# Expert weights of a MoE layer: seven places behind one request queue, or six behind two

## The chip, the cores and the metric

The kernel runs on one core of one Trainium2 chip. The core has TensorE (matrix products, PE in the profile), VectorE (DVE), ScalarE (ACT), GpSimd (POOL) and the sync engine (SP). SP and GpSimd both ask for transfers here; the same 16 DMA engines carry them between HBM and the on-chip memory. The metric is the device time of one execution in microseconds (us).

## What is computed

One decoder layer: attention and a matrix memory first, then a mixture of experts, of which this case touches the weights alone. In the reference's words, cut to what matters:

```python
topv, topi = lax.top_k(logits, 4)              # 320 tokens, 32 experts
gu = xb @ p['w_gu'][e] + p['b_gu'][e]          # w_gu: (32, 1024, 2048), float32
act = (up + 1.0) * gate * sigmoid(1.702 * gate)   # gate, up: clamped halves of gu
out += (act @ p['w_down'][e] + p['b_down'][e]) * weight   # w_down: (32, 1024, 1024)
```

Each expert has 8 MB of `w_gu` and 4 MB of `w_down`, all float32, 403 million bytes for 32 experts. Each is read from HBM once.

## The kernel before

After attention and routing, TensorE goes through a list of blocks. A block is one expert with up to 32 of its tokens, so an expert has one, two or three blocks, one after the other; the number of blocks is found by the routing while the kernel runs, and the engines read it from a table (`ints`). The first expert always stands first, and the expert with the fewest tokens last.

An expert's weights come as six units of 2 MB, each a transfer of 128 partition rows of 16 KB: four quarters of `w_gu` (units 0 to 3, here q0 to q3) and two down units of `w_down` (units 4 and 5, here d4 and d5). The tile `ring` has six places of one unit each, and each unit of an expert has its fixed place. All blocks of an expert read the same six places, so a place is free only when the expert's last block has read it; TensorE counts these readings in `unit_read[0..5]`.

TensorE's order within a block b (`expert_block`, L1060): bias rows, q0, q1, then `down` of block b-1 (d4, d5 of that block's expert, L1034), the routing weights, the gather of block b+1, q2, the sums of block b-1 (first half), q3, the sums (second half). The down product of a block thus runs inside the next block.

The order of requests is written out by hand on SP (`expert_weights`, L2318). For expert e it waits, unit by unit, until the last block of expert e-1 has read the place, and asks for units 0 to 4. Unit 5 doesn't go into its place directly: a further place, `landing` (L303, at the end of `region`), holds it. SP waits until GpSimd has emptied the landing (`piece_moved`), and then asks for unit 5 of the next expert, e+1 (`fill_landing`, L2314); only then the loop goes on to expert e+1. GpSimd's loop (L2250) waits until TensorE has read unit 5 of expert e-1 and until the landing is filled, and copies the unit in four pieces (`tensor_copy`, L2260) into the place in the ring. For unit 5 TensorE waits on `piece_moved` (L1038). All six units of the first expert, and unit 5 of the second, are asked for before the tables are known.

The lines on which the order hangs:

```python
sp.wait_ge(unit_read[i], blocks_before)                       # L2326
send_unit(i, expert, ring[:, moe_slot[i], :])...              # L2328
sp.wait_ge(piece_moved[i], PIECES * e + PIECES)               # L2341
fill_landing(i, bass.ds(after, 1))                            # L2342
```

Of the kernel before, what the change touches and what calls it, by code (L numbers as in the profile page):

```python
# [29 lines left out]
KT = D // P  # L30
# [3 lines left out]
NT = TP + TS  # L34
# [5 lines left out]
NE = 32  # L40
# [6 lines left out]
RING = 6  # L47
LANDED_APART = (5,)
LANDINGS = len(LANDED_APART)
PIECES = 4  # L50
REGION = 18120
UNIT = 4096
# [82 lines left out]
def build(nc, I, O, const_at, n_const, n_keep, n_late):  # L135
    ctx = ExitStack()
    with ctx:
# [164 lines left out]
        x1_sq = Area(REGION - KT * NT).take(KT, NT)  # L302
        landing = [region[:, REGION + KT * NT - UNIT:REGION + KT * NT]]  # L303
        assert E.at <= REGION - KT * NT
# [88 lines left out]
        bias_in = sem("bias_in")  # L393
        landing_filled = [sem(f"landing_filled{i}") for i in range(LANDINGS)]
        piece_moved = [sem(f"piece_moved{i}") for i in range(LANDINGS)]
        tables = sem("tables")
# [139 lines left out]

        B_GATE, B_UP, B_Y, B_HG, B_SUM = 0, 1, 2, 3, 4

        block = ctx.enter_context(nc.Block())
# [3 lines left out]
        def _(pe):  # L543
# [490 lines left out]
            def down(expert):  # L1034
                for half in range(2):
                    i = 4 + half
                    if i in LANDED_APART:
                        pe.wait_ge(piece_moved[LANDED_APART.index(i)], PIECES * expert + PIECES)  # L1038
                    else:
                        pe.wait_ge(unit_landed[moe_slot[i]], 16 * expert + (landed_base[i] + 16))  # L1040
                    u = ring[:, moe_slot[i], :].rearrange("p (r f) -> p r f", r=4)
                    for r in range(4):
                        last = spread(B_Y, actT[:, 4 * half + r, :], lambda cols: u[:, r, cols],
                                      half == 0 and r == 0, half == 1 and r == 3)
                    last.then_inc(unit_read[i], 1)
# [1131 lines left out]
        def _(pool):  # L2177
# [65 lines left out]

            for i, n in enumerate(LANDED_APART):
                pool.wait_ge(unit_landed[moe_slot[n]], landed_base[n] + 16)
                for piece in range(PIECES):
                    at = PIECES * i + piece
                    pool.memset(pool_word[:, at:at + 1], 0.0).then_inc(piece_moved[i], 1)
            pool.wait_ge(tables, 1)
            with pool.Fori(1, NE) as e:  # L2250
                before = pool.value_load(ints[0:1, bass.ds(e + (AT_BLOCKS - 1), 1)], min_val=1,
                                         max_val=MAX_BLOCKS)
                filled = nc.snap(16 * e, [mybir.EngineType.Pool])
                for i, n in enumerate(LANDED_APART):
                    pool.wait_ge(unit_landed[moe_slot[n]], landed_base[n] + 16)
                    pool.wait_ge(unit_read[n], before)
                    pool.wait_ge(landing_filled[i], filled)
                    for piece in range(PIECES):
                        part = slice(UNIT // PIECES * piece, UNIT // PIECES * (piece + 1))
                        pool.tensor_copy(ring[:, moe_slot[n], part], landing[i][:, part])\  # L2260
                            .then_inc(piece_moved[i], 1)

# [9 lines left out]
        def _(sp):  # L2272
# [28 lines left out]

            gu = I["w_gu"].rearrange("e (p c j) f -> e c p j f", c=4, j=2)
            dn = I["w_down"].rearrange("e (p h r) f -> e h p r f", h=2, r=4)

            def send_unit(i, expert, dst):
# [7 lines left out]

            def fill_landing(i, expert):  # L2314

                send_unit(LANDED_APART[i], expert, landing[i]).then_inc(landing_filled[i], 16)

            def expert_weights(expert, blocks_before):  # L2318
                for i in range(RING):
                    if blocks_before is None:  # L2320
                        sp.wait_ge(*last_use[units[len(units) - RING + i][0]])
                    elif i in LANDED_APART:
                        continue
                    else:

                        sp.wait_ge(unit_read[i], blocks_before)  # L2326

                    send_unit(i, expert, ring[:, moe_slot[i], :]).then_inc(unit_landed[moe_slot[i]], 16)  # L2328

            expert_weights(slice(0, 1), None)  # L2330
            sp.wait_ge(*full("h2", 2, 1))
            fill_landing(0, slice(1, 2))
            sp.wait_ge(tables, 1)
            with sp.Fori(1, NE - 1) as e:
                before = sp.value_load(ints[0:1, bass.ds(e + (AT_BLOCKS - 1), 1)], min_val=1,
                                       max_val=MAX_BLOCKS)
                this = sp.value_load(ints[0:1, bass.ds(e + AT_ORDER, 1)], min_val=0, max_val=NE - 1)  # L2337
                after = sp.value_load(ints[0:1, bass.ds(e + (AT_ORDER + 1), 1)], min_val=0, max_val=NE - 1)  # L2338
                expert_weights(bass.ds(this, 1), before)
                for i in range(LANDINGS):  # L2340
                    sp.wait_ge(piece_moved[i], PIECES * e + PIECES)  # L2341
                    fill_landing(i, bass.ds(after, 1))  # L2342
            expert_weights(bass.ds(sp.value_load(ints[0:1, AT_ORDER + NE - 1:AT_ORDER + NE], min_val=0,
# [43 lines left out]
```

## Time and profile before

| | us |
|---|---|
| median of 3 executions | 1575.48 (1575.45 to 1588.09) |
| the profiled execution | 1579.45 |
| its span, first to last instruction | 1577.7 |
| TensorE busy in it (16217 matmul records) | 1337.2 (85%) |
| VectorE, ScalarE, GpSimd busy | 678.1, 207.3, 183.8 |

The span is that of the profiled execution, which differs from the median by itself. Shares of busy time are averages over stages with different limits, so they have to be read stage by stage. "PEclk" is the granted clock of TensorE as a share of the higher of its two levels (2.4 GHz; 0.5 is the lower, 1.2 GHz). A DMA share near 1 means that all 16 DMA engines carry packets all the time. The profile names a DMA queue q1 where SP asked and q0 where GpSimd did.

### The profile page before, as it was taken

Reading aid. Unit: us, or ns where it says so; the run is one execution under the profiler, and the core shown is the slowest. Engines: PE = TensorE matmul, PEld = TensorE weight load, DVE = VectorE, ACT = ScalarE, POOL = GpSimd, SP = SyncE. Lnnn points to the kernel's source line nnn. Section 1 sums busy time; section 2 is a strip of 40 time slices with the busy share of each in tenths; the row PEclk is TensorE's granted clock in tenths of the full one; section 3 lists DMA queues with packets and bytes.
Section 4 is the critical chain, followed back from the end, with each engine's and each line's share of the span. In section 5 each row is a group of like instructions: output and inputs, shape, how many; then the busy total and the mean of one; then the engine's idle time right before and its main releaser. Section 6 shows DMA issues by size and latency. Waiting matters only on the chain.

```text
span 1577.7 us, 40508 instructions
## 1 busy us (share of the span) xinstructions
PE 1337.2 (85%) x16217; PEld 742.1 (47%) x16218; DVE 678.1 (43%) x1456; ACT 207.3 (13%) x471; POOL 183.8 (12%) x240
## 2 busy tenths in 40 slices
PE   5988989999999679979999696967948969769793
PEld 2455656367676435544555353433524534335352
DVE  2444656444624435443445243433433435225344
ACT  1134432311110310000000000000000000000001
POOL 2021410000000001111211211211211211111200
PEclk8999989988899789998999897978978989879897
DMA  9754991940192459789999999999999997996961
GB/s 355 267 172 145 368 395 68 368 168 1 32 339 111 160 213 421 326 365 420 421 427 427 429 428 430 417 408 430 426 428 422 425 396 311 425 431 258 429 290 69
DMA packets 63234, 505.66 MB, mean 321 GB/s; under 512 B 6528, under 2 KB 6648, under 8 KB 35316
## 3 DMA queue, kind: packets, MB, share of 16 engines
q1 hardware_dynamic: 55396, 480.98, 74.2%
q0 software_dynamic: 7792, 24.08, 4.7%
q8 instruction: 27, 0.44, 0.1%
q14 instruction: 19, 0.16, 0.0%
HBM read 499.92 MB, written 5.11 MB: 320 GB/s over the span
## 4 chain that ended last, share of the span: by engine, by line
PE 61%; DMA 16%; DVE 8%; issue 7%; ACT 2%; SPq 2%; POOL 2%; POOLq 0%; ACTq 0%; DVEq 0%
PE psum L545 58%; DMA ring<-in_w_gu 14%; PE psum L714 2%; DMA ring<-in_w_ada 2%; POOL ring L2260 2%; ACT region L1876 1%; DVE region L1795 1%; DVE region L1325 1%; SPq L2312 1%; DVE region L1170 1%; PE psum L746 1%; DVE region L1292 0%; DVE region L1777 0%; SPq L2337 0%; SPq L2338 0%
## 5 line engine op out<-in xcount | busy, mean ns | idle before, releaser
L545 PE MATMUL psum<-ring,region 128*32 128x256 f32 (+3 forms) x11328 | 726.8, 392 | 137.5 <-DMA ring<-in_w_gu 133.0
L545 PEld LDWEIGHTS psum<-ring,region 128*32 128x32 f32 (+2 forms) x11328 | 389.2, 115 | 446.6 <-DMA ring<-in_w_gu 155.9
L545 PE MATMUL psum<-region 128*32 128x256 f32 (+11 forms) x2708 | 253.6, 423 | 20.2 <-DVE region L1214 9.0
L2260 POOL COPY ring<-region 128x1024 f32<-128x1024 f32 x124 | 123.7, 1041 | 881.2 <-PE psum L545 881.2
L1777 DVE TENSOR_TENSOR region<-region,psum 128x1280 f32<-128x1280 f32 x110 | 161.4, 1467 | 119.1 <-PE psum L545 119.1
L1876 ACT ACTIVATE region<-psum 128x256 f32<-128x256 f32 (+6 forms) x165 | 73.1, 448 | 805.7 <-PE psum L545 713.6
L1739 DVE TENSOR_SCALAR region<-psum,region 128x320 f32<-128x320 f32 x55 | 30.3, 551 | 344.7 <-PE psum L545 344.7
L545 PE MATMUL psum<-region,ring 128*128 128x320 f32 (+1 forms) x640 | 170.3, 421 | 1.5 <-DVE region L1580 1.5
L545 PEld LDWEIGHTS psum<-region 128*32 128x32 f32 (+6 forms) x2708 | 102.0, 138 | 146.0 <-issue 91.7
L545 PEld LDWEIGHTS psum<-region,ring 128*128 128x128 f32 x640 | 117.2, 193 | 49.0 <-issue 5.6
L2151 ACT ACTIVATE region<-region 128x256 f32<-128x256 f32 x55 | 22.9, 416 | 330.3 <-DVE region L1795 330.3
L1725 DVE TENSOR_SCALAR region<-region 128x32 f32<-128x32 f32 x168 | 29.8, 236 | 81.2 <-issue 81.2
L714 PE MATMUL psum<-keep,ring 128*128 128x128 f32 x256 | 40.3, 294 | 8.7 <-ACT region L1876 4.4
L530 POOL DMA_DIRECT2D ring<-in_cache_v x64 | 34.4, 537 | 76.2 <-issue 76.2
L714 PEld LDWEIGHTS psum<-keep,ring 128*128 128x128 f32 x256 | 28.9, 147 | 18.7 <-DVE region L1325 10.1
L1749 DVE STREAM_TRANSPOSE region<-psum 128x256 f32<-128x256 f32 x56 | 25.2, 450 | 28.3 <-PE psum L545 27.9
L545 PE MATMUL psum<-oT,bias_hot 96*32 96x256 bf16 x440 | 22.3, 278 | 17.2 <-ACT region L1876 16.2
L1810 DVE STREAM_TRANSPOSE region<-region 128x256 f32<-128x256 f32 x55 | 35.9, 653 | 1.9
L545 PE MATMUL psum<-region,keep 128*128 128x320 f32 (+8 forms) x96 | 31.3, 458 | 6.1 <-ACT region L2113 2.9
L1325 DVE COPY region<-psum 128x512 f32<-128x512 f32 x32 | 22.1, 692 | 18.9 <-PE psum L714 17.9
L545 PE MATMUL psum<-ring,cT 128*32 128x512 f32 x192 | 24.1, 646 | 6.7 <-DMA ring<-in_w_ada 6.7
L545 PEld LDWEIGHTS psum<-oT,bias_hot 96*32 96x32 bf16 x440 | 8.2, 94 | 43.5 <-issue 41.3
(320 smaller groups left out, 768.9 us busy)
## 6 DMA issues: line engine op xcount, KB each, us to landing
ring<-in_w_gu SPq DMA_DIRECT2D x128, 2048.0 KB, 11.9
ring<-in_w_down SPq DMA_DIRECT2D x33, 2048.0 KB, 10.5
region<-in_w_down SPq DMA_DIRECT2D x31, 2048.0 KB, 9.6
ring<-in_w_ada SPq DMA_DIRECT2D x12, 2048.0 KB, 14.7
ring<-in_w_in SPq DMA_DIRECT2D x11, 2048.0 KB, 18.6
ring<-in_cache_k SPq DMA_DIRECT2D x64, 256.0 KB, 5.1
ring<-in_cache_v POOLq DMA_DIRECT2D x64, 256.0 KB, 5.1
ring<-in_w_out SPq DMA_DIRECT2D x2, 2048.0 KB, 21.2
```

What stands on the lines that cost most here:

```text
L530: engine.dma_start(dst[:, g, :], cache[bass.ds(page, 1), :, :].rearrange("o p c -> p (o c)"))\
L545: return pe.matmul(out, lhsT, rhs, start=start, stop=stop, skip_group_check=True)
L714: last = pe.transpose(out[:, P * h:P * h + P], kc[:, g, P * h:P * h + P], ident)
L1325: dve.tensor_copy(kTb[:, :, PAGE * g:PAGE * g + PAGE], bank("kTb", b, g).rearrange("p (h k) -> p h k", h=H))\
L1725: last = dve.tensor_scalar(sel[:, j, :], lanes[:, 0:SLOTS], pos[:, j, column], None, ALU.is_equal)
L1739: dve.tensor_scalar(selwT, psum[:, B_SUM, 0:NT], place[:, round_], None, ALU.is_equal)\
L1749: dve.transpose(hg_next, psum[:, B_HG, 0:WIDE].rearrange("q (p r) -> q r p", r=8))\
L1777: dve.tensor_tensor(acc_pairs[:, r], acc_pairs[:, r], psum[:, B_SUM:B_SUM + GROUPS, 0:NT], ALU.add)\
L1810: dve.transpose(actT, act_u.rearrange("q (p r) -> q r p", r=8)).then_inc(act_turned, 1)
L1876: return act.activation(out, src, ACT.Copy)
L2151: act.activation(act_s, act_g, ACT.Sigmoid, scale=ALPHA).then_inc(gate_sig, 1)
L2260: pool.tensor_copy(ring[:, moe_slot[n], part], landing[i][:, part])\
```

## The change

The two down units get a queue of their own. SP asks for the four quarters only. GpSimd asks for both down units, straight into their places in the ring, each when TensorE has read it; it no longer copies. The landing, its two semaphores and the early request for unit 5 are gone; TensorE waits for a down unit on a semaphore of its own for each (`down_landed`). The order of the work on TensorE, the six places and the transfers themselves (2 MB, 128 rows of 16 KB) stay as they are.

```diff
-LANDED_APART = (5,)
...
-        landing = [region[:, REGION + KT * NT - UNIT:REGION + KT * NT]]
...
+        down_landed = [sem(f"down_landed{i}") for i in range(2)]
...
             def down(expert):
                 for half in range(2):
                     i = 4 + half
-                    if i in LANDED_APART:
-                        pe.wait_ge(piece_moved[LANDED_APART.index(i)], PIECES * expert + PIECES)
-                    else:
-                        pe.wait_ge(unit_landed[moe_slot[i]], 16 * expert + (landed_base[i] + 16))
+                    pe.wait_ge(down_landed[half], 16 * expert + 16)
...
# GpSimd
+            def down_weights(expert, before):
+
+                for i in range(4, RING):
+                    if before is None:
+                        pool.wait_ge(*last_use[units[len(units) - RING + i][0]])
+                    else:
+                        pool.wait_ge(unit_read[i], before)
+                    src = dn[expert, i - 4].rearrange("o p r f -> p o (r f)")
+                    dst = ring[:, moe_slot[i], :].rearrange("p (o f) -> p o f", o=1)
+                    pool.dma_start(dst, src).then_inc(down_landed[i - 4], 16)
+
+            down_weights(slice(0, 1), None)
             pool.wait_ge(tables, 1)
             with pool.Fori(1, NE) as e:
                 before = pool.value_load(ints[0:1, bass.ds(e + (AT_BLOCKS - 1), 1)], min_val=1,
                                          max_val=MAX_BLOCKS)
-                filled = nc.snap(16 * e, [mybir.EngineType.Pool])
-                for i, n in enumerate(LANDED_APART):
-                    pool.wait_ge(unit_landed[moe_slot[n]], landed_base[n] + 16)
-                    pool.wait_ge(unit_read[n], before)
-                    pool.wait_ge(landing_filled[i], filled)
-                    for piece in range(PIECES):
-                        part = slice(UNIT // PIECES * piece, UNIT // PIECES * (piece + 1))
-                        pool.tensor_copy(ring[:, moe_slot[n], part], landing[i][:, part])\
-                            .then_inc(piece_moved[i], 1)
+                this = pool.value_load(ints[0:1, bass.ds(e + AT_ORDER, 1)], min_val=0, max_val=NE - 1)
+                down_weights(bass.ds(this, 1), before)
...
# SP
             def expert_weights(expert, blocks_before):
-                for i in range(RING):
+                for i in range(4):
...
-            sp.wait_ge(*full("h2", 2, 1))
-            fill_landing(0, slice(1, 2))
...
                 expert_weights(bass.ds(this, 1), before)
-                for i in range(LANDINGS):
-                    sp.wait_ge(piece_moved[i], PIECES * e + PIECES)
-                    fill_landing(i, bass.ds(after, 1))
```

## Rows read from the trace of the kernel before

**Rows 1.** By windows (us); busy time and count by engine; granted clock, DMA share, GB/s.
```profile
800.00:840.00 40.00, 39.19 (x668) 20.81 (x660) 20.56 (x43) 2.93 (x8) 4.00 (x4) 1.00 1.01 428
1280.00:1320.00 40.00, 38.24 (x642) 19.96 (x646) 16.06 (x33) 2.59 (x7) 3.99 (x4) 1.00 0.67 280
```

**Rows 2.** Timeline of TensorE: start, length, idle before; two blocks' bias rows.
```profile
746.14 0.40 PE L545 MATMUL psum<-oT,bias_hot 96*32 96x256 bf16 x8 [0.27 <-ACT region L1876]
...
760.90 0.40 PE L545 MATMUL psum<-oT,bias_hot 96*32 96x256 bf16 x8 [0.27 <-ACT region L1876]
```

**Rows 3.** Timeline of SP's requests: first request, time to the last, count.
```profile
588.88 0.33 SPq L2312 DMA_DIRECT2D ring<-in_w_down  x1
...
763.24 11.93 SPq L2312 DMA_DIRECT2D ring<-in_w_gu  x4
...
966.55 1.89 SPq L2312 DMA_DIRECT2D ring<-in_w_gu  x4
988.62 0.33 SPq L2312 DMA_DIRECT2D ring<-in_w_down  x1
...
1285.10 0.33 SPq L2312 DMA_DIRECT2D ring<-in_w_down  x1
...
1533.82 0.33 SPq L2312 DMA_DIRECT2D ring<-in_w_down  x1
```

**Rows 4.** Timeline of TensorE behind a one-block expert, 978 to 995 us.
```profile
978.17 3.64 PE L545 MATMUL psum<-ring,region 128*32 128x256 f32 x32 [10.94 <-DMA ring<-in_w_gu]
983.07 7.04 PE L545 MATMUL psum<-ring,region 128*32 128x256 f32 x96 [1.26 <-DMA ring<-in_w_gu]
...
994.60 1.93 PE L545 MATMUL psum<-ring,region 128*32 128x256 f32 x32
```

**Rows 5.** Waits of SP: who was waited for; us in total, times, longest.
```profile
SPq L2312 <- POOL ring L2260: 157.4, 30, 5.3
```

**Rows 6.** Requests' landing: GpSimd's pages 114:118; SP's 577.53, lone 674.81, 1533.82.
```profile
DMA to landing us min/median/max: 3.2/3.2/3.3
...
DMA to landing us min/median/max: 16.4/16.4/16.4
...
DMA to landing us min/median/max: 7.2/7.2/7.2
...
DMA to landing us min/median/max: 9.0/9.0/9.0
```

**Rows 7.** DMA packets: 448:454 and 160:200 by queue; whole 40:60, 443:458, 800:840.
```profile
q0 software_dynamic: 162, 0.81, 54.8%
q1 hardware_dynamic: 163, 0.67, 46.3%
...
q1 hardware_dynamic: 4010, 7.36, 51.2%
q0 software_dynamic: 2310, 7.58, 50.1%
...
DMA packets 3867, 7.60 MB, mean 380 GB/s; under 512 B 165, under 2 KB 165, under 8 KB 3865
...
DMA packets 1200, 4.79 MB, mean 320 GB/s; under 512 B 128, under 2 KB 144, under 8 KB 1104
...
DMA packets 1178, 17.11 MB, mean 428 GB/s; under 512 B 134, under 2 KB 134, under 8 KB 134
```

**Rows 8.** Timelines of TensorE and GpSimd at the experts' start and end.
```profile
583.31 7.08 PE L545 MATMUL psum<-ring,region 128*32 128x256 f32 x96 [2.92 <-DMA ring<-in_w_gu]
...
1535.50 3.99 POOL L2260 COPY ring<-region 128x1024 f32<-128x1024 f32 x4 [40.28 <-PE psum L545]
...
1543.97 3.66 PE L545 MATMUL psum<-ring,region 128*32 128x256 f32 x64 [1.44 <-DVE region L1810]
```

**Rows 9.** Timeline of TensorE behind another one-block expert, 1281 to 1292 us.
```profile
1281.21 5.39 PE L545 MATMUL psum<-ring,region 128*32 128x256 f32 x96 [1.25 <-DMA ring<-in_w_gu]
...
1291.09 1.93 PE L545 MATMUL psum<-ring,region 128*32 128x256 f32 x32
```

## What it will do to the time: the prediction

> **What bounds the kernel now.** I read the table by windows first, for the stretch in which the experts run (from about 570 us to 1548 us). In it the DMA engines are at share 1.01 and 428 GB/s while TensorE is busy for 39.2 of 40 us: two limits lie on top of each other [rows 1]. One unit of 2 MB (2.097 million bytes) costs 2.097/428 = 4.9 us of all DMA engines, so an expert (six units) costs 29.4 us. TensorE's timeline gives one block as 760.90 − 746.14 = 14.76 us [rows 2]. So an expert of two blocks takes 29.5 us on TensorE and 29.4 us on the DMA engines; one of a single block leaves TensorE waiting 14.6 us for data; one of three leaves the DMA engines without a free place, as where their share falls to 0.67 [rows 1].
>
> Then the sync engine's timeline (SP's queue). For a two-block expert the four quarters q0 to q3 are requested over 11.9 us, each when TensorE has read the old one, as in the row at 763.24 [rows 3]. Behind a one-block expert all four go out within 1.9 us (the row at 966.55; there are 11 such rows), and then TensorE waits: it idles 10.94 us for q0, 1.26 us for q1, and goes on at 983.07 [rows 3, 4]. I call the moment at which q1 lands a restart. The 11 restarts are where this change acts, since elsewhere each place is asked for at TensorE's reading in either kernel.
>
> **The change, part by part.**
> *The copies.* 31 times four copies leave GpSimd (the group of four at 1535.50 takes 4.0 us), and with them SP's 30 waits for them, 157.4 us, 5.3 us at most [rows 5, 8]. Worth: nothing. GpSimd's work is on no path of TensorE here (blocks with and without a copy take the same 14.76 us, the copies come every second block), and the DMA engines stay at 1.01 with those waits in the stretch: units asked for earlier cover them. If the cover were gone, the waits would come into view one by one (rival E).
>
> *The seventh place.* What it held was the second down unit of the next expert. It doesn't alter when a quarter can be asked for: between q3 of one expert and q0 of the next two down units pass in both kernels, only which two differs. So the DMA engines' lead over TensorE, counted in quarters, stays. What must be met is that the second down unit (d5) is now asked for only when its predecessor has been read. At the two-block pace: q0 is asked for 2.34 us after a last block begins (763.24 − 760.90), that is at 748.5 for the block at 746.14; all six units are through by 748.5 + 7.2 − 4.9 + 29.4 = 780.2; d5 is read behind q0, q1 and d4, three units of 1.8 us (two take 3.66 at 1543.97), in the block at 760.90 + 14.76 = 775.7, so from 781.1 [rows 2, 3, 6, 8]. Slack 0.9 us: cost nothing, but no reserve.
>
> *The quarters of the sync engine.* Without the wait for the copy and the unit behind it, q0 and q1 of the next expert are asked for as soon as they are read, about 12 us earlier behind a one-block expert. The DMA engines have no free time there, so total time isn't gained; order is changed.
>
> *The down units on GpSimd's queue.* Its two requests replace one SP request and one further-place request, and a wait is added in front of them for TensorE's reading of d4 and d5; behind the first stands only the second, read 1.8 us later, and nobody else. A 256 KB page that GpSimd asks for lands after 3.2 us; less its 0.6 us at 428 GB/s that is an overhead of 2.6 us, against 7.2 − 4.9 = 2.3 for a lone unit from SP [rows 6]. The real price is the sharing. In the one dense stretch where both queues are full, their packets alternate, 162 to 163 [rows 7]; in another they move 7.58 and 7.36 MB [rows 7]. So a down unit, which stood behind q3 so far, now takes half of the DMA engines from q3 as soon as it is asked for.
>
> Step by step at a restart, from q1's landing, with everything counted in landing times. q2 lands at 4.9, q3 alone at 9.8. *Fast form* (restart 1281.21, six of 11): d4 is read and asked for at 3.9, competes from 6.5; q3 has 3.3 us left, at half rate 6.6, and lands at 13.1. TensorE wants it at 1291.09 − 1281.21 = 9.9 [rows 3, 9]. It waits 3.2 us. *Slow form* (restart 983.07, five of 11; matmuls behind the idle time run at about half speed, q0's took 3.64 us instead of 1.93): d4 at 5.55, competes from 8.15, q3 lands at 11.4, wanted at 994.60 − 983.07 = 11.5 [rows 3, 4]. No wait.
>
> What of it lasts? The next q0 is asked for 2.34 us into the second block, which starts a block less its q0 (14.76 − 1.9) after a fast restart, at 15.2 + 3.2 = 18.4 with the wait, and 1.6 later than 15.2, at 16.8, after a slow one; its first bytes move 2.3 later, at 20.7 or 19.1. The four units under way (q2, q3, d4, d5) end at 4 × 4.9 = 19.6. So the DMA engines lose 1.1 us per fast restart, none per slow one. Where three blocks follow, TensorE sets the time and the whole wait counts: GpSimd's idle times of 40.28 us mark these experts (four rows, at 694.69, 1331.02, 1464.14 and 1535.50) [rows 8]; the last three begin with a restart, two fast, one slow.
>
> Before the change the wait just ahead of a restart is 1.26 us [rows 4]; after it q0, which now shares with d4 instead of standing behind two down units, comes one unit sooner; q1 still comes four units after q3. So that wait grows to about 6 us and more restarts should be slow. A slow one costs TensorE 11.5 − 9.9 = 1.6 itself. I take the middle of 1.6 and 3.2, 2.4, for the two three-block ones, and half of 1.1 for three of the other four fast ones (the fourth is followed by another one-block expert, which asks at once).
>
> *Both ends.* Expert 1: q3 lands 16.4 us after its request at 577.53, 10.6 after the restart at 583.31; d4, asked for at 588.88, competes from 8.2 and pushes q3 to 13.0, wanted at 11.5 as in the slow form: 1.5 us, TensorE-paced from there [rows 3, 6, 8]. Expert 31: d4 and d5 both now go out at the end (d4 asked for at 1533.82, landing 9.0 later in 1542.8; so q3 was through at 1537.9); q3's rest and two units end at 1537.9 + 9.8 = 1547.7; TensorE reads d5 from 1543.97 + 1.83 = 1545.8: 1.9 us [rows 3, 6, 8].
>
> Sum: 2 × 2.4 + 3 × 0.55 + 1.5 + 1.9 = +9.9 us. The profiled execution took 1579.45 us (span 1577.7 and 1.7 around it), and so would take 1589; the median of the runs, 4.0 us lower, becomes 1575.5 + 10 = 1585.5. Bounds: nothing, if the slow form hides everything (a gain below that is excluded by DMA engines at 1.01, which have no time to give back); 3 × 3.2 + 7 × 1.1 + 1.5 + 1.9 = +21 if all restarts are fast.
>
> **Rivals.**
> *B, hidden.* The queues are served in order of asking; then q3 comes as before and only the ends cost: +3, 1578.5. Against it the alternation [rows 7].
> *C, GpSimd's units starve: slower.* SP's units go out in packets of 16 KB (17.11 MB in 1178 − 134). If GpSimd's rows of 16 KB go out in packets like those of the cache pages (3.3 KB on average, from rows of 2 KB), say 4 KB, d4 and d5 get a fifth of each engine while SP has requests. Behind a one-block expert SP holds five units (q3 and the next four): they take 5 × 4.9 × 1.25 = 30.6 us, in which the two down units get 6.1 of their 9.8 us; d5 lands 3.7 us behind the last quarter. From there TensorE needs 15.2 − 3.6 (q1, d4) + 2.3 = 13.9 us to the next q0's first bytes, and the DMA engines have work until the next d5 has come, asked for after this one's reading, for 1.8 + 2.6 + 4.9 = 9.3 of them: 4.6 us lost at ten restarts, +46, 1621.5. It decides once GpSimd's packets are half of SP's or less. Against it: of 1200 packets between 443 and 458 us, 96 have 8 KB or more, just three GpSimd loads of 32 rows of 8 KB; those rows weren't cut, but none had 16 KB [rows 7]. The Trainium skill (DMA: Bandwidth & Descriptors, section SWDGE vs HWDGE vs iDMA) calls a packet of a software queue "≤4096 B preferably"; by that rule this rival, not the sum, would come. The 8 KB packets speak against it as a limit.
> *D, mixing costs rate.* In the stretch of alternation only 246 GB/s moved [rows 7]. At that rate the four units after a restart take 34 us, 14.5 more: +160. But there the rows went to 32 partitions; with 128 the mix moved 14.9 MB in 40 us, 374 GB/s, against 380 from SP alone [rows 7], which is nearest. Its lower bound is 0.
> *E, faster.* If the DMA engines idled in SP's 30 waits, one of their 5.3 us each would give back 30 us: 1545. The share of 1.01 excludes it [rows 1, 5].
>
> **How the numbers follow.** Forecast 0.62, of which 0.12 lies over 1% (15.8 us) as its range is 0 to +21; B 0.13; C 0.15; D 0.05; E 0.05, half of it over 1%. One per cent is about what a measurement of this kernel can tell from no change. Slower 0.12 + 0.15 + 0.05 = 0.32; faster 0.03; same 0.65. Range: from 1573 (a little under B) to 1624, at C, which leaves out half of C, D and E: under 0.2. The forecast's own range is 1575 to 1597.
>
> **What would show it.** Right: no GpSimd copies; waits of TensorE for a quarter shortly behind restarts; q0's wait shorter, q1's longer; blocks of 14.76 us elsewhere; 428 GB/s kept. C: TensorE waits for down units. D: less than 420 GB/s at share 1. The sum is wrong if the two queues don't share evenly, or if the matmuls behind an idle time run otherwise.

## The result, and the profile after

The changed kernel takes 1600.43 us in the median of four runs (1599.54 to 1605.1), the kernel before beside it 1577.63 (1575.45 to 1588.09): a ratio of 1.0136, 95% interval [1.0103, 1.0168]. It is slower by more than 1%. Its profiled execution has a span of 1597.8 us against 1577.7, 20.1 more. Where they went is read by setting the blocks' starts (the bias rows of TensorE's timeline, [rows 2]) and the end of both traces against each other:

| stretch | before | after | more | predicted |
|---|---|---|---|---|
| start of the span to the first block | 566.9 | 567.3 | +0.3 | 0 |
| experts 0 to 5 (from here to the first block of expert 6) | 179.2 | 178.8 | -0.4 | +1.5 |
| experts 6 to 22, mostly two blocks and one | 504.0 | 512.9 | +8.9 | +1.1 |
| experts 23 to 30, with all but one of the three-block experts | 277.9 | 280.3 | +2.4 | +5.35 |
| expert 31: its block's start to the end of the last down product | 20.0 | 24.5 | +4.5 | +1.9 |
| to the landing of the last output | 26.1 | 26.7 | +0.6 | 0 |
| behind the last output | 3.6 | 7.3 | +3.7 | 0 |

Windows of the kernel after (stretch, busy time and count of PE, PEld, DVE, ACT, POOL, granted clock, DMA share, GB/s), to be set beside [rows 1]:

```profile
800.00:840.00 40.00, 37.56 (x632) 19.57 (x628) 19.91 (x39) 3.04 (x8) 1.05 (x2) 1.00 1.00 415
840.00:880.00 40.00, 37.88 (x630) 19.21 (x625) 17.53 (x38) 2.70 (x7) 2.11 (x4) 1.00 0.98 404
1280.00:1320.00 40.00, 33.14 (x496) 16.20 (x500) 12.15 (x25) 2.21 (x6) 1.05 (x2) 0.83 0.70 294
```

Where the DMA engines moved 428 GB/s they now move 415 and 404, with a share still near 1, and TensorE, at full clock, is busy for 37.6 of 40 us instead of 39.2. So the loss is there already where experts of two blocks follow each other, not only behind one-block experts.

TensorE's timeline of the kernel after, 814 to 822 us (start, length, operation, and in brackets the idle time before it):

```profile
814.41 1.93 PE L543 MATMUL psum<-ring,region 128*32 128x256 f32 x32
...
818.82 1.93 PE L543 MATMUL psum<-ring,region 128*32 128x256 f32 x32 [1.72 <-DMA ring<-in_w_gu]
...
821.68 0.40 PE L543 MATMUL psum<-oT,bias_hot 96*32 96x256 bf16 x8 [0.18 <-issue]
```

DMA queues of the kernel after (packets, MB, share of 16 engines), 811 to 814 us and then 815 to 819 us:

```profile
q1 hardware_dynamic: 82, 1.31, 101.9%
```
```profile
q0 software_dynamic: 103, 1.69, 98.5%
q1 hardware_dynamic: 12, 0.05, 3.0%
```

GpSimd asks for d4 at 811.58; q3, asked for by SP at 804.30, lands only at 818.77, 6.71 us behind q2 instead of 4.9, and TensorE waits 1.72 us for it. In the kernel before the same q3, asked for at 804.35, landed at 816.64, and d4 stood behind it. The lines show where the two meet: only at the end of q3. Behind each unit's 128 packets of 16 KB the trace has 16 packets of 4 bytes, which I take for one from each engine that is through with its part; the unit lands with the last of them. Of q3's, 13 come by 815.45 us, and the last three at 816.04, 817.42 and 818.41. Only three of q3's packets of 16 KB begin after 815 us. The packets don't name their engine, but q3's last ones stand in line at 814.77, 815.98 and 817.19, 1.21 us apart though each takes 0.61, and the last packet of 4 bytes 1.21 us behind: room for one packet of d4 between any two. Three such turns are the 1.8 us by which q3 is late. In seven of the nine late cases at the pace of two blocks q3 is 1.20 to 1.24 us late, which would be two such turns.

The second half of the loss follows. Because the block ends later, SP asks for the next q0 only at 824.01, 2.7 us before the last of the six units in flight lands (826.69). This q0 lands at 832.92, 6.23 us behind that unit; while the engines are full, a unit follows the one ahead of it after 4.9 us. They ran dry for 1.3 us. But the q0 before this one was late too, 6.5 us behind its predecessor (802.22 behind 795.70), with no late q3 ahead of it: it was asked for only 3.0 us ahead, where the kernel before, with seven places, had asked 4.3 us ahead and lost nothing.

TensorE's timeline behind the one-block expert 10, first of the kernel before, then of the kernel after (another such case of before: [rows 4]):

```profile
890.08 3.64 PE L545 MATMUL psum<-ring,region 128*32 128x256 f32 x32 [10.72 <-DMA ring<-in_w_gu]
894.97 5.39 PE L545 MATMUL psum<-ring,region 128*32 128x256 f32 x96 [1.25 <-DMA ring<-in_w_gu]
```

```profile
889.47 3.64 PE L543 MATMUL psum<-ring,region 128*32 128x256 f32 x32 [6.54 <-DMA ring<-in_w_gu]
898.03 6.80 PE L543 MATMUL psum<-ring,region 128*32 128x256 f32 x96 [4.92 <-DMA ring<-in_w_gu]
904.76 0.45 PE L543 MATMUL psum<-hmT 96*128 96x320 bf16 x2
905.14 1.64 PE L543 MATMUL psum<-region 128*32 128x256 f32 x24
906.71 1.93 PE L543 MATMUL psum<-ring,region 128*32 128x256 f32 x32
...
909.32 1.93 PE L543 MATMUL psum<-ring,region 128*32 128x256 f32 x32
```

Here the wait only changes its owner: 6.54 us for q0 and 4.92 for q1, in sum 11.5, where the kernel before waited 10.72 and 1.25, in sum 12.0. Behind the restart no wait for q3 comes. Now q0 and q1 share the engines with d4 and d5 of the expert ahead, and evenly; DMA queues from 882 to 888 us:

```profile
q1 hardware_dynamic: 92, 1.31, 51.0%
q0 software_dynamic: 94, 1.28, 49.8%
```

What does change is TensorE's speed. The 96 matmuls behind the restart take 6.80 us instead of 5.39. Windows of the 3 us from the restart on, of the kernel before and then of the kernel after (the granted clock is the third number from the end):

```profile
895.00:898.00 3.00, 3.00 (x56) 1.82 (x60) 0.00 (x0) 0.00 (x0) 0.00 (x0) 1.00 1.00 426
```
```profile
898.00:901.00 3.00, 2.97 (x31) 1.39 (x35) 0.00 (x0) 0.00 (x0) 0.00 (x0) 0.51 1.03 437
```

In the 3 us behind q1's landing the changed kernel has a clock of 0.50 to 0.55 at all eleven restarts; the kernel before has 1.00 at six of them and 0.50 at five. All 44 restarts of the four profiled kernels with both down units on GpSimd's queue in packets of 16 KB ran so, and 21 of 44 in the four with a single queue. In the first four q1 comes 8.0 to 9.8 us behind q0, in the others 4.9. What decides it within a single queue isn't shown: in the kernel before, the restarts at 894.97 (clock 1.00) and 983.07 (0.50) came behind nearly the same waits.

The last down unit in TensorE's timeline of the kernel after (before: [rows 8]):

```profile
1559.92 3.50 PE L543 MATMUL psum<-ring,region 128*32 128x256 f32 x32 [2.77 <-DMA ring<-in_w_down]
```

DMA packets of the whole kernel after:

```profile
DMA packets 63234, 505.66 MB, mean 316 GB/s; under 512 B 6528, under 2 KB 6648, under 8 KB 35316
...
q0 software_dynamic: 17008, 158.30, 24.4%
```

The kernel before has the same counts of packets, 63234 in all and 35316 under 8 KB: GpSimd's rows of 16 KB go out whole.

### The profile page after: what moved, and what is told of

Same layout as the page of the kernel before. It is cut to its first block, busy times and chain, and to the rows that moved or that the text cites. A ratio compares the mean times of both kernels' runs of the same rounds, so it can differ in the third digit from the quotient of the medians.

```text
span 1597.8 us, 40240 instructions
## 1 busy us (share of the span) xinstructions
PE 1353.2 (85%) x16217; PEld 744.7 (47%) x16218; DVE 679.1 (43%) x1456; ACT 208.6 (13%) x471; POOL 93.7 (6%) x176
## 2 busy tenths in 40 slices
DMA packets 63234, 505.66 MB, mean 316 GB/s; under 512 B 6528, under 2 KB 6648, under 8 KB 35316
## 4 chain that ended last, share of the span: by engine, by line
PE 55%; DMA 31%; DVE 7%; issue 5%; ACT 2%; SPq 0%; ACTq 0%; DVEq 0%; POOLq 0%; POOL 0%
PE psum L543 52%; DMA ring<-in_w_gu 21%; DMA ring<-in_w_down 8%; DMA ring<-in_w_ada 2%; PE psum L712 2%; ACT region L1871 1%; DVE region L1320 1%; DVE region L1790 1%; PE psum L744 0%; DVE region L1772 0%; DVE region L1287 0%; DVE region L1598 0%; DVE region L1862 0%; ACT region L2166 0%; DVE region L1203 0%
## 5 line engine op out<-in xcount | busy, mean ns | idle before, releaser
L543 PE MATMUL psum<-ring,region 128*32 128x256 f32 (+3 forms) x11328 | 739.3, 396 | 141.0 <-DMA ring<-in_w_gu 131.2
L543 PE MATMUL psum<-region 128*32 128x256 f32 (+11 forms) x2708 | 257.2, 426 | 21.1 <-DVE region L1209 9.0
L2248 POOL DMA_DIRECT2D ring<-in_w_down x64 | 33.8, 528 | 1023.0 <-PE psum L543 1023.0
L1320 DVE COPY region<-psum 128x512 f32<-128x512 f32 x32 | 22.1, 692 | 18.4 <-PE psum L712 17.4
L543 PEld LDWEIGHTS psum<-region,keep 128*128 128x128 f32 (+4 forms) x96 | 21.2, 251 | 17.2 <-issue 5.3
## 6 DMA issues: line engine op xcount, KB each, us to landing
ring<-in_w_ada SPq DMA_DIRECT2D x12, 2048.0 KB, 14.1
ring<-in_w_up_a SPq DMA_DIRECT2D x1, 2048.0 KB, 20.1
```

What stands on the lines that cost most here:

```text
L543: return pe.matmul(out, lhsT, rhs, start=start, stop=stop, skip_group_check=True)
L1320: dve.tensor_copy(kTb[:, :, PAGE * g:PAGE * g + PAGE], bank("kTb", b, g).rearrange("p (h k) -> p h k", h=H))\
L2248: pool.dma_start(dst, src).then_inc(down_landed[i - 4], 16)
```

## The experiments

Three theories. **S**: the second queue costs the time, since down units that nobody needs yet take half of the DMA engines from a quarter that is needed next. **P**: the seventh place costs it, since six places leave no reserve. **R**: the engines move less while they mix two queues.

### One queue, six places

SP asks for all six units; GpSimd asks for none. Against the changed kernel:

```diff
-            down_weights(slice(0, 1), None)
...
-                down_weights(bass.ds(this, 1), before)
...
-                for i in range(4):
+                for i in range(RING):
...
-                    send_unit(i, expert, ring[:, moe_slot[i], :]).then_inc(unit_landed[moe_slot[i]], 16)
+                    send_unit(i, expert, ring[:, moe_slot[i], :]).then_inc(
+                        unit_landed[moe_slot[i]] if i < 4 else down_landed[i - 4], 16)
```

> Six places, no landing, no copies, but all six units are asked for by SP in one queue (q0 to q3, d4, d5). Theory S (sharing: a down unit of GpSimd's queue takes half of the DMA engines from q3): nothing is shared, so what is left is the end, where d4 and d5 both come late: +2 to +6 us against the kernel before. Theory R (mixing: two queues at once move 404 to 420 GB/s where one moves 428, at a DMA share of 1.0): the same +2 to +6, with 426 to 429 GB/s in the dense stretches. Theory P (the lost seventh place: d5 can only be asked for when the old one has been read): nearly all of the loss of the changed kernel stays, +15 to +20; only the 3.7 us that the changed kernel shows behind its last output go.

Measured: 1590.13 us, before 1579.56 beside it; ratio 1.0041 [1.0008, 1.0075]. Less than half of the loss stays (10.6 us by the medians, 6.5 by the ratio). Experts 6 to 22 take 507.6 us, 3.6 more than before, and with GpSimd idle 3.6 us lie behind the last output as before. That speaks against P as the main cause, and P is in it all the same. TensorE's timeline of this run, at the pace of two blocks:

```profile
764.38 5.37 PE L543 MATMUL psum<-ring,region 128*32 128x256 f32 x96
770.90 1.29 PE L543 MATMUL psum<-ring,region 128*32 128x256 f32 x20 [1.16 <-DMA ring<-in_w_down]
```

TensorE waits 1.16 us for d5, a wait that the prediction excluded with 0.9 us of slack. The request it hangs on, q0 at 736.38, and the time to its landing:

```profile
736.38 11.94 SPq L2296 DMA_DIRECT2D ring<-in_w_gu  x4
```
```profile
DMA to landing us min/median/max: 9.9/9.9/9.9
```

It was asked for 2.9 us before the last unit ahead of it landed (739.31), and landed at 746.28, 7.0 behind that one instead of 4.9. In the kernel before the same q0 was asked for 3.15 us ahead and landed 5.1 behind, so leads this short cost something or almost nothing, from case to case. For scale: three profiles of the changed kernel's loop (this kernel, and two below that leave the loop's traffic as it is) took 512.9, 511.4 and 511.7 us for experts 6 to 22.

### One unit of six on GpSimd's queue, seven places

The kernel before, but GpSimd fills the landing itself, right behind its copies (`fill_landing` is now a request of GpSimd's):

```diff
 # GpSimd, behind the four copies
+                        pool.wait_ge(piece_moved[i], PIECES * e + PIECES)
+                        fill_landing(i, bass.ds(after, 1))
 # SP
-                    sp.wait_ge(piece_moved[i], PIECES * e + PIECES)
-                    fill_landing(i, bass.ds(after, 1))
```

> The kernel before with its seventh place and its copies, but GpSimd asks for the landing's fill itself, right behind its copies, so one unit of six goes through the second queue and SP waits for no copy. Theory P: no loss, 0 to +2 us against before. Theory S: d5 takes half of the DMA engines from the quarters that stand in SP's queue, about half of the changed kernel's loss, +5 to +10. Theory R: half as much mixing, 415 to 424 GB/s in the dense stretches, +5 to +10. The end behind the last output is half of the changed kernel's extra 3.7 us, if that goes by the number of rows that GpSimd asked for.

Measured: 1587.76 us against 1579.56; ratio 1.0038 [1.0010, 1.0067]. That is 8.2 us more by the medians and 6.0 by the ratio, in the range given for S. But 6.1 us lie behind the last output (+2.5), at GpSimd's end, and experts 6 to 22 take 506.8 us (+2.7). Without the end it is between P and S, and separates them poorly.

### All units on GpSimd's queue

As one_queue, with the loop over the six units on GpSimd and none on SP.

> As one_queue, but the one queue is GpSimd's: all six units are asked for by GpSimd in order. Theories S and R (both need two queues at once): as one_queue in the experts, 426 to 429 GB/s, and a longer end behind the last output (three times 3.7 us, if that goes by the number of rows), so +8 to +17 us against before. A further theory W (GpSimd's queue itself moves its rows slower than SP's): 400 to 415 GB/s in the dense stretches, +30 to +60 us.

Measured: 1610.51 us against 1579.56; ratio 1.0175 [1.0107, 1.0244]; experts 6 to 22 520.8 us, 13.2 more than one_queue. Windows of one_queue, and then of this run:

```profile
700.00:1200.00 500.00, 405.48 (x6433) 202.04 (x6428) 195.31 (x403) 29.48 (x80) 0.00 (x0) 0.91 1.00 422
```
```profile
700.00:1200.00 500.00, 405.85 (x6380) 201.11 (x6372) 195.42 (x403) 29.45 (x80) 52.77 (x100) 0.90 0.99 413
```

There is nothing to mix here, and still 413 GB/s: theory W, which was to show less than 415. But the queue isn't slow at moving. A packet of 16 KB takes 0.611 us in the median in either queue. The units start later. GpSimd asks for q0 2.83 us after the last block's beginning, SP in one_queue 2.33, so more units are asked for with a lead under 4.2 us (22 against 16 in experts 6 to 22). And at the same lead they start later: a unit asked for 3.6 to 4.2 us ahead of the landing of its predecessor follows it after 5.33 us on average here (20 cases), after 5.06 us in one_queue (13) and 5.15 in the kernel before (15). Whether these two make up all of the 13.2 us wasn't tried.

### Two queues, seven places

The changed kernel with the landing given back; GpSimd asks for d4 straight into its place (`first_down`) and for d5 into the landing (`fill_landing`):

```diff
 # GpSimd's loop, kernel before
+                pool.wait_ge(unit_read[4], before)
+                first_down(bass.ds(this, 1))
...
+                        pool.wait_ge(piece_moved[i], PIECES * e + PIECES)
+                        fill_landing(i, bass.ds(after, 1))
```

> The changed kernel's two queues with the seventh place given back: GpSimd asks for both down units (d4 straight into its place, d5 into the landing, which it copies on as before), SP for the four quarters only. Theory P (what the change lost is the place's reserve, since the two-block pace has no slack for a late transfer): TensorE waits for no down unit, the blocks of two-block experts go back to 14.76 us, and from the first block to the last one it is at most 7 us longer than before (the run with one unit on GpSimd's queue was 7 longer); with 3.7 us at GpSimd's end the time is +4 to +10 us against before. Theory S (the sharing of the DMA engines between q3 and d4 costs it): both down units still share, the changed kernel's loss stays, +16 to +23 us.

Measured: 1597.76 us against 1580.65; ratio 1.0112 [1.0068, 1.0155]. This decides between the theories. With the place back TensorE waits for no down unit any more, and 17.1 of the changed kernel's 22.8 us stay (medians): S, of which 3.6 lie at GpSimd's end (7.2 us behind the last output). The waits of its TensorE are for quarters alone:

```profile
PE psum L549 <- DMA ring<-in_w_gu: 139.3, 44, 6.6
```

and one of them is the same as in the changed kernel, q3 beside d4 at the pace of two blocks:

```profile
816.93 1.29 PE L549 MATMUL psum<-ring,region 128*32 128x256 f32 x20 [1.07 <-DMA ring<-in_w_gu]
```

Experts 6 to 22 take 518.8 us, 14.8 more than before.

### Output by SP

The changed kernel; the three output transfers at the end are asked for by SP.

```diff
-                pool.dma_start(dst, y_out[0:n, j, :]).then_inc(y_stored, 16)
+                sp.dma_start(dst, y_out[0:n, j, :]).then_inc(y_stored, 16)
```

> The changed kernel, with the three output transfers asked for by SP instead of GpSimd. In the trace of the changed kernel GpSimd's last DRAIN takes 6.85 us behind the last output (3.16 before), in the run with all units on its queue 7.18. If that DRAIN is work of GpSimd's queue that the 64 down units leave behind, it now lies beside the tail of 20 us and the end behind the last output falls from 7.3 us to 3 or less: 4 to 6 us faster than the changed kernel, +14 to +19 against before. If it is a wait for the outputs, it stays at about 7 us. Theories S and P say nothing here.

Measured: 1591.89 us against 1580.65; ratio 1.0085 [1.0059, 1.0111], where the changed kernel has 1.0136; +13.4 us by the ratio, just under the +14 to +19 expected. The last output lands at 1584.77 and the span ends at 1585.2: 0.4 us instead of 7.3. So the end behind the last output is GpSimd's DRAIN, and it can be hidden. Its requests, by the timeline of this run:

```profile
1578.70 1.91 SPq L2324 DMA_DIRECT2D out_y_prompt<-region  x2
1581.83 0.56 SPq L2324 DMA_DIRECT2D out_y_sample<-region  x1
```

The same on the kernel before:

> The kernel before, with the three output transfers asked for by SP instead of GpSimd, as in sp_output. GpSimd's last DRAIN (3.16 us in the kernel before) then lies beside the tail, and the end behind the last output, 3.6 us, falls to the 0.4 us that sp_output shows: 3 us faster, a ratio of 0.998, and so faster than both kernels. If SP's requests land later than GpSimd's, half of it or nothing.

Measured: 1576.54 us against 1579.61, ratio 0.9989 [0.9966, 1.0011]. The medians and the trace (0.4 us behind the last output) go as expected, but the interval holds 1: faster than before isn't shown.

### Smaller packets for the down units

First each row of 16 KB as four neighbouring rows of 4 KB, in one request:

> The changed kernel, with each row of 16 KB of a down unit asked for as four rows of 4 KB, into the same places. Rival C of the prediction: the DMA engines take one packet of each queue in turn, so the down units get a fifth of each engine while SP has requests; TensorE waits for down units, and the kernel takes 40 to 70 us more than before. If instead the engines share by bytes, it is as the changed kernel, +20. Theory S: q3 is now hardly pushed back, so its wait of 4.9 us behind one-block experts goes to 1.5 or less, whatever the down units then cost.

Measured: 1596.57 us against 1580.65, +16, one run. It is no experiment on packets: neighbouring rows were joined, and GpSimd's packets had 16 KB as before. It serves as a second look at the changed kernel: experts 6 to 22 take 511.7 us (512.9 there, 511.4 in sp_output). Then four requests for a unit, whose rows lie apart:

```diff
+                    for r in range(4):
+                        src = dn[expert, i - 4, :, r, :].rearrange("o p f -> p o f")
+                        dst = ring[:, moe_slot[i], D * r:D * r + D].rearrange("p (o f) -> p o f", o=1)
+                        pool.dma_start(dst, src).then_inc(down_landed[i - 4], 16)
```

> The changed kernel, each down unit asked for by GpSimd in four requests of 128 rows of 4 KB (rows that lie apart, so that a packet has 4 KB). Rival C of the prediction: a packet of each queue in turn, so the down units get a fifth of each engine while SP has requests, TensorE waits for down units, and the kernel takes 40 to 70 us more than before. Theory S: the quarters are hardly pushed back then, TensorE's waits for q3 behind one-block experts go from 4.9 us to 1.5 or less, and those for q0, q1 and q3 between two-block experts go. If the engines share by bytes, the waits and the time stay as in the changed kernel, +20.

Measured: 1655.0 us against 1579.61, +75, one run. Its DMA queues between 896 and 902 us, and TensorE's waits in its experts:

```profile
q1 hardware_dynamic: 143, 2.08, 81.4%
q0 software_dynamic: 142, 0.52, 21.1%
```
```profile
PE psum L543 <- DMA ring<-in_w_down: 126.3, 26, 10.1
PE psum L543 <- DMA ring<-in_w_gu: 52.6, 23, 4.3
```

Packet by packet, 143 to 142, so a fifth of the bytes for the queue with small packets. The Trainium skill (DMA: Bandwidth & Descriptors, section Queues, rings and completion order) says that each engine takes turns between the queues packet by packet; this row agrees. TensorE's waits for quarters fall from 131.2 us in the changed kernel to 52.6, and those for down units rise from 5.0 to 126.3. So rival C's mechanism is real; what the change lacks is its condition.

### TensorE's work cut, so that the DMA engines set the time

The same cut of TensorE's expert work in four kernels:

```diff
-                steps = [(j, q) for j in range(2) for q in range(2)] if c < 3 else [(0, 0), (1, 0), (0, 1), (1, 1)]
+                steps = [(1, 1)] if c < 3 else [(1, 0), (1, 1)]
...
-                    for r in range(4):
+                    for r in (3 * half,):
```

> The kernel before with a quarter to a half of TensorE's expert work: of each quarter q0 to q2 one of four groups of matmuls, of q3 two, of each down unit one of four; the rest is left out, every transfer stays. The experts are then bound by the DMA engines: 403 MB at 428 GB/s, 941 us from the first unit to the last, so about 1530 to 1550 us in all, with 425 to 430 GB/s in every stretch of the experts.

> The changed kernel with the same part of TensorE's expert work left out. Theory R (two queues at once move less): 404 to 420 GB/s in the stretches of the experts and 15 to 35 us longer than the kernel before with the same work left out. Theories S and P (the transfers move as well, only when they come differs): 425 to 430 GB/s, and within 8 us of it (3.7 of them at GpSimd's end).

> one_queue (six places, one queue of SP) with the same part of TensorE's expert work left out as in thin_before and thin_after, so that the DMA engines alone set the time. From the first block to the last one thin_before took 923 us and thin_after 955. If the six places let the DMA engines run dry (theory P), 940 to 958 us here; if it is the second queue alone (theory S), 920 to 930 us.

> landing_both (seven places, both down units on GpSimd's queue) with the same part of TensorE's expert work left out. From the first block to the last one: theory P 920 to 932 us as thin_before, theory S 940 to 960 us as thin_after.

Measured, first block to last: 923 us for the kernel before, 945 for one queue with six places, 948 for two queues with seven, 955 for the changed kernel (one profile each). Windows of the four in this order:

```profile
700.00:1200.00 500.00, 272.59 (x2976) 95.03 (x2976) 203.61 (x416) 31.76 (x84) 67.81 (x68) 0.73 1.01 428
```
```profile
700.00:1200.00 500.00, 277.14 (x2886) 93.41 (x2886) 197.77 (x405) 31.02 (x81) 0.00 (x0) 0.73 1.01 428
```
```profile
700.00:1200.00 500.00, 263.51 (x2830) 93.30 (x2830) 194.34 (x399) 30.90 (x79) 85.42 (x102) 0.72 1.00 422
```
```profile
700.00:1200.00 500.00, 264.11 (x2826) 91.99 (x2830) 193.04 (x398) 30.93 (x79) 17.96 (x34) 0.73 0.99 419
```

By the whole length both theories hold: each of the two parts costs 22 to 25 us here, and both together 32. By the windows they part: where one-block and two-block experts follow each other, six places cost nothing (428), two queues 6 to 9 GB/s. The one queue with six places loses 12.4 us in experts 0 to 5 and 14.6 from expert 24 on, where the four three-block experts lie (expert 3, and three of the last eight), and is 5.4 us faster in between.

Is it R, then? The traces say no. In the changed kernel the queues between 1080 and 1120 us are

```profile
DMA packets 1180, 17.22 MB, mean 431 GB/s; under 512 B 129, under 2 KB 129, under 8 KB 129
...
q1 hardware_dynamic: 840, 12.17, 71.4%
q0 software_dynamic: 340, 5.05, 29.6%
```

at full rate with both at work. Sorted by whole microseconds between experts 6 and 22, the changed kernel moves 418.7 GB/s in the 126 us in which each queue carries over a fifth of the bytes, and 416.1 in the other 386; of the 14.1 us that it lacks there against 428.5 GB/s (the kernel before with TensorE's work cut), 11.2 are lost in those 386. With TensorE's work cut it is 419.2 (163 us) against 414.6 (351 us). So mixing isn't where the rate falls. What is lost is lost between units. I added up, over the 102 units that land while experts 6 to 22 run, the time from one landing to the next beyond 4.89 us:

| kernel | lost between units, us | experts 6 to 22, more than before, us |
|---|---|---|
| before | 5.7 | |
| one queue, six places | 7.3 | +3.6 |
| one unit of six on GpSimd's queue, seven places | 7.8 | +2.7 |
| the changed kernel | 14.5 | +8.9 |
| two queues, seven places | 20.3 | +14.8 |
| all on GpSimd's queue | 21.8 | +16.8 |

The second column less 5.7 is the third within 2 us in every kernel. Such a sum is the last landing less the first, less a constant, so it goes with the length of the stretch by itself and doesn't say whether the DMA engines or TensorE made it longer. That is said by the four kernels with TensorE's work cut, where it is 0.0, 0.1, 9.5 and 13.4 us in the order above: there the transfers alone lose it, and only with two queues.

## Why the prediction was right or wrong

The sign was more likely "the same" (0.65) than "slower" (0.32); it is slower, by 1.36% where the forecast said 0.63%. The time lies in the stated range, 1573 to 1624, only because that reaches up to rival C, which didn't come; the forecast's own range ended at 1597. The mechanism, sharing packet by packet between a quarter and a down unit, is what the runs show. The place at which it acts and the sizes were wrong.

- *What bounds the kernel: right.* TensorE and the DMA engines at 29.5 and 29.4 us per expert; that is why so little lateness could hide.
- *Copies worth nothing: not contradicted.* They were not tried alone. The runs with them (seven places, one unit or two on GpSimd's queue) aren't slower for it by anything that the waits show.
- *"It doesn't alter", slack 0.9 us for the seventh place: wrong.* The failed number is 2.3 us from request to first bytes, taken from a lone unit (7.2 - 4.9). Behind a running unit a request 2.9 us ahead came 2.1 us late in one_queue. Units asked for 4.2 to 5 us ahead followed after 4.91 us on average in the kernel before (32 cases); with shorter leads some follow after 4.9 and others up to 2 us late. The place is worth 6 to 11 us: 3.6 between experts 6 and 22, the rest at the start, from expert 23 on and at the end.
- *Sharing at restarts, 3.2 us in the fast form, nothing in the slow one: wrong.* The prediction said that more restarts should be slow, and all eleven are, with the clock near 0.5. So d4 is asked for 5.8 to 6.8 us after a restart in all eleven cases, not 3.9, and q3 lands 4.9 to 5.5 behind q2. Both terms that hang on it (4.8 and 1.65) fall as worked out. But "none per slow one" for the DMA engines was wrong too: behind the five restarts among experts 7 to 22 with two blocks the next q0 is asked for 16.6 to 17.4 us after q1's landing (15.2 in the fast form), and lands 0.8 to 2.2 us late, 6.8 us in sum; the same five lost 2.1 in the kernel before. The changed waits ahead of a restart (q0's shorter, q1's longer, about 5 us for the 6 forecast) came.
- *"Blocks of 14.76 elsewhere": wrong.* At the pace of two blocks in nine cases among experts 8 to 23 d4 is asked for 4.5 to 5.7 us behind q1's landing, and q3 lands 6.1 to 6.7 behind q2, not 4.9. I had put this sharing at restarts only, with the words that each place is asked for at TensorE's reading in either kernel. That is true, but in one queue the request stood behind q3. What q3 loses in the case looked at isn't half of all engines either, but three turns behind packets of d4, at its very end.
- *The chain from a late q3 to a late q0 to dry engines: right, but it is not the only one,* and it was priced at 1.1 us per fast restart. Of the ten q0's that follow a two-block expert between experts 7 and 22, nine land late, by 0.8 to 2.2 us, 12.3 in sum (2.1 in the kernel before). Three of them follow a late q3 at the pace of two blocks (1.3, 1.8 and 0.8 us), a fourth q0 behind a late q3 came on time; five follow a slow restart (6.8 us), at which q3 was late by 0.6 us once and otherwise on time; one (1.6 us, at 802.22) follows neither. That sharing and not the missing place makes most of this is read from the run with two queues and seven places, where it stays; how much the clock alone is worth wasn't tried.
- *Start +1.5: wrong* (-0.4, though one_queue and four_kb show +3.3 and +2.7). *End +1.9:* 2.1 to 2.3 in one_queue, four_kb and sp_output (last block to last output: 48.3, 48.1 and 48.3 us, before 46.1), 5.2 in the profiled execution of the changed kernel, whose last down unit was read at half speed behind a longer wait (3.50 us; 1.93 in the other two with two queues).
- *GpSimd's end: missing.* 3.7 us that no step thought of.
- *Rival B* fell with the alternation. The prediction's own row for it, 162 to 163, was weaker than it read: 52 of GpSimd's 162 packets there have 4 bytes. The 1.21 us between q3's last packets and the 143 to 142 of four_split show it. *Rival C's* premise was false and its mechanism right: +46 forecast for it, +75 measured with 4 KB packets. The rule of the Trainium skill beside it (DMA: Bandwidth & Descriptors, section SWDGE vs HWDGE vs iDMA, at most 4096 B "preferably") doesn't hold for these packets, which have 16384 B. *Rival D* had the right sign of its mark, less than 420 GB/s at a share near 1, and the wrong reason: dry moments, not mixing. *Rival E* fell.

Open: why two queues with seven places lose more between experts 6 and 22 (14.8 us) than with six (8.9). In that trace a fill of the landing asked for at 816.12 lands 6.35 us behind d4, since it waits for the copies first; that this is all of the difference wasn't tried.

## What to carry to other kernels

Two queues don't add bandwidth where one already fills the DMA engines; they give the order of transfers away, half of each engine goes to whatever the second queue holds, needed or not (92 packets to 94 behind a one-block expert). A transfer can land a microsecond or two late though nearly all of its packets were in time, and TensorE went on at about half its clock at all 44 restarts with such a second queue. Where transfers and TensorE are equally long, keep one queue in the order of need, and count a request for such units as in time only if it comes about 4 us before the engines run out, not by the latency of a lone transfer. A buffer that seems to have slack may be what hides that lead.

## What the runs showed of the hardware

GpSimd's last DRAIN took 3.17 us where it had asked for none of the expert units, 5.71 after 31 of them, 6.85 after 64, 7.17 after 192, but 2.93 after 256 requests of 512 KB, so it doesn't simply go by their number; with the outputs on SP's queue it lies beside the tail (14.76 us of it there, from the last d5's request on). Neighbouring rows of 4 KB in one request of GpSimd left as packets of 16 KB. A DMA share of 1.00 or 1.01 went with anything from 411 to 428 GB/s: a packet that takes longer counts as busy all the while (0.611 us is the median for 16 KB; in the changed kernel 181 of SP's 740 packets in the 5 us from the requests for the nine late q0's took over 0.7 us, and 227 of the 12343 others between experts 6 and 22), so the rate, not the share, shows whether the engines are full.
